# A recurrent core on one Trainium2 core: sample heads in pairs on both halves of the partitions, prompt chunk maps by halves of rows

**Profiler page.** The page is one execution under the profiler, slowest core; times in us unless marked ns, Lnnn a source line. Parts: engine busy times, 40 slices in busy tenths (PEclk is TensorE's granted clock), DMA queues, the critical chain, the costliest instruction groups (busy, mean ns, idle before and its releaser), DMA issues. The chain is left out here.

```text
span 2815.9 us, 34250 instructions
## 1 busy us (share of the span) xinstructions
PE 2583.5 (92%) x13680; PEld 1442.8 (51%) x13680; DVE 748.5 (27%) x1366; ACT 454.5 (16%) x899; POOL 177.2 (6%) x180
## 2 busy tenths in 40 slices
PE   7999998999988888988699797799999999999996
PEld 4656765555554766766544555444333433443332
DVE  1045702122113635545420211211111121111112
ACT  2121023333323312112100212000000000000001
POOL 0000003011010122223000000000000000000000
PEclk9999999999998869779799986899999999999998
DMA  5512353777762101000244215399999999999996
GB/s 176 165 60 90 120 163 110 273 247 272 266 222 76 64 8 24 1 16 14 106 155 149 91 60 190 135 420 407 392 406 404 391 405 405 403 393 389 405 420 243
DMA packets 198788, 615.14 MB, mean 218 GB/s; under 512 B 37566, under 2 KB 113149, under 8 KB 147501
## 3 DMA queue, kind: packets, MB, share of 16 engines
q1 hardware_dynamic: 186045, 572.78, 53.2%
q0 software_dynamic: 10272, 35.96, 3.9%
q10 hardware_dynamic: 2320, 4.23, 0.4%
HBM read 600.66 MB, written 15.01 MB: 219 GB/s over the span
## 5 line engine op out<-in xcount | busy, mean ns | idle before, releaser
L360 PE MATMUL bank<-ht,w 128*128 128x320 f32 (+1 forms) x1888 | 566.3, 441 | 3.7 <-PEq L237 2.6
L2481 PE MATMUL bank<-wexp,fr 128*64 128x512 f32 x2048 | 445.7, 593 | 1.5 <-DVE fr L2392 1.5
L360 PEld LDWEIGHTS bank<-ht,w 128*128 128x128 f32 (+1 forms) x1888 | 342.0, 192 | 140.5 <-issue 29.5
L2481 PEld LDWEIGHTS bank<-wexp,fr 128*64 128x64 f32 x2048 | 149.1, 137 | 282.8 <-issue 281.5
L2534 PE MATMUL bank<-wexp,ut 128*64 128x512 f32 x1024 | 223.5, 594 | 11.4 <-ACT ut L2444 11.0
L2399 DVE TENSOR_TENSOR x<-x,bank 128x512 f32<-128x512 f32 x160 | 110.0, 688 | 376.4 <-PE bank L2493 368.4
L2534 PEld LDWEIGHTS bank<-wexp,ut 128*64 128x64 f32 x1024 | 72.0, 137 | 152.5 <-issue 136.5
L2461 PE MATMUL bank<-oh,hn 128*128 128x256 f32 x512 | 129.4, 396 | 8.2 <-DVE oh L2385 6.8
L1082 PE MATMUL bank<-work,fr 128*128 128x512 f32 x256 | 116.4, 614 | 6.7 <-DMA work<-in_w_out 5.7
L2493 PE MATMUL bank<-ys,sg 128*128 128x512 f32 x256 | 115.8, 606 | 2.0 <-ACT sg L2434 2.0
L2461 PEld LDWEIGHTS bank<-oh,hn 128*128 128x128 f32 x512 | 93.1, 192 | 46.3 <-issue 27.3
(11 more groups left out here) (403 smaller groups left out, 2686.7 us busy)
## 6 DMA issues: line engine op xcount, KB each, us to landing
wexp<-in_w_e SPq DMA_DIRECT2D x384, 1024.0 KB, 12.2
w<-in_w_in SPq DMA_DIRECT2D x29, 2048.0 KB, 8.6
work<-in_cache_k SPq DMA_DIRECT2D x64, 512.0 KB, 5.4
x<-in_cache_v POOLq DMA_DIRECT2D x64, 512.0 KB, 5.7
work<-in_w_out SPq DMA_DIRECT2D x4, 2048.0 KB, 19.1
work<-in_w_out SPq DMA_DIRECT2D x2, 4096.0 KB, 13.2
work<-in_w_cq SPq DMA_DIRECT2D x1, 4096.0 KB, 13.8
ckk<-in_cache_mem_k SPq DMA_DIRECT2D x8, 512.0 KB, 7.7
```

The lines of the kernel that those rows point to most:

```text
L360: ins = e.matmul(self.bank[self.bank_no[n]][:width, 0:TOK], self.w[:, c % 2, k, j:j + width], self.ht[:, k, :], start=(k == 0), stop=(k == ...
L2481: ins = e.matmul(half(bank[u // 4], a_), xg[buf][:, kk, P * h + SLOTS * a_:P * h + SLOTS * a_ + SLOTS], w[:, u % RING, a_, DE * k:DE * k + ...
```

**Timings so far.**

| what | us |
|---|---|
| median of three runs | 2816.4 (2814.28 to 2817.8) |
| profiled execution, its time | 2817.6 |
| its span in the trace | 2815.9 |
| the core in it, first turn to the next block's first matmul | 966.56 to 1388.30, 421.7 |
| two sample quads of the first eight heads / of the second | 62.6 / 72.8 |
| the eight prompt quads together | 256.5 |
| the tail | 29.9 |

**Computes.**

```python
def step(S, inp):
    r_t, k_t, v_t, kk_t, a_t, w_t = inp
    sa = jnp.einsum('bhij,bhj->bhi', S, -kk_t)
    S = S * w_t[:, :, None, :] + sa[..., None] * (kk_t * a_t)[:, :, None, :] + v_t[..., None] * k_t[:, :, None, :]
    return S, jnp.einsum('bhij,bhj->bhi', S, r_t)
```

**Change tried.** For the sample tile the four-head quads become one quad of eight heads per group. The two heads of a feature pair stand on the two halves of the partitions, and each matmul comes twice: rows 0 to 63 into output partitions 0 to 63, and rows 64 to 127 into 64 to 127, of the same bank (`each`, r = 0 and 1). The turns to token-major become plain matmuls with half of the identity. MAP and ADD need two passes through their banks (`b`). For the prompt tiles MAP and ADD are split by halves of rows: rows 0 to 63 hold chunks 0 to 3 and rows 64 to 127 chunks 4 to 7, so each half needs only 4 x 64 = 256 columns (`E = 4`), and goes to its own bank (`MAPB[r]`, `ADDB[r]`). The spread operands shrink with it. `places` gives a sample quad two places at each of its eight spots. Parts that only follow in indices are left out here.

```diff
+    em4 = p[:, None] // CP % 4 == np.arange(4)[None, :]
+    em8 = p[:, None] % SS // CS == np.arange(8)[None, :]
...
+    tms, bxs, vxs = view(wf, 10240, 4, 4, HD), view(xf, 0, 4, 8, HD), view(xf, 2048, 4, 8, HD)
...
-    E = 8
+    E = 4
...
     def quads():
+        k = 0
         for gi, (hg, ti) in enumerate(GROUPS):
             t0, m = TILES[ti]
-            for q in range(2):
-                yield 2 * gi + q, gi, hg, ti, t0, m, q, 4 * hg + 2 * q
+            for q in range(1 if ti == 2 else 2):
+                yield k, 2 * gi + q, gi, hg, ti, t0, m, q, 4 * hg + 2 * q
+                k += 1
...
+    def places(ti, q, spot):
+        return (2 * spot, 2 * spot + 1) if ti == 2 else (8 * q + spot,)
...
+                if ti == 2:
+                    em = cw("em8").unsqueeze(2).to_broadcast([P, 8, HD])
+                    for dst, col in ((bxs, 1), (vxs, 3)):
+                        for v_ in range(4):
+                            ins = g.tensor_tensor(dst[:, v_, :, :], tms[:, v_, col, :].unsqueeze(1).to_broadcast([P, 8, HD]), em, ALU.mult)
...
+                em = cw("em4").unsqueeze(2).to_broadcast([P, E, P])
                 for dst, col in ((bx, 1), (vx, 3)):
                     for p_ in range(2):
-                        g.tensor_tensor(dst[:m, p_, 0:E, :], tm[:m, p_, col, :].unsqueeze(1).to_broadcast([m, E, P]),
-                                        em.to_broadcast([m, E, P]), ALU.mult).then_inc(bv_spread, 1)
+                        g.tensor_tensor(dst[:, p_, 0:E, :], tm[:, p_, col, :].unsqueeze(1).to_broadcast([P, E, P]), em, ALU.mult).then_inc(bv_spread, 1)
...
+                for i in range(2 if ti == 2 else 0):
+                    v.wait_ge(ab_made, 6 * k + 2 * i + 2)
+                    v.tensor_tensor((ab, ak)[i][:, :, :, 0:m], bank[2 + 2 * i][:, :].rearrange("s (h a t) -> s h a t", h=4, a=2),
+                                    two.unsqueeze(1).to_broadcast([P, 4, 2, m]), ALU.mult).then_inc(ab_read, 2)
...
+                ne = E if ti < 2 else 8
+                em = cw("em4" if ti < 2 else "em8").unsqueeze(2).to_broadcast([P, ne, HD])
                 for h in range(4):
-                    v.tensor_tensor(wx[:m, h, 0:E, :], xx[:m, h, HD:P].unsqueeze(1).to_broadcast([m, E, HD]), em, ALU.mult).then_inc(w_spread, 1)
+                    v.tensor_tensor(wx[:, h, 0:ne, :], xx[:, h, HD:P].unsqueeze(1).to_broadcast([P, ne, HD]), em, ALU.mult).then_inc(w_spread, 1)
...
+                            for p_ in (2 * b, 2 * b + 1):
+                                for r in (0, 1):
+                                    c = HD * (4 * (p_ % 2) + i)
+                                    ins = e.matmul(half(bank[b][:, c:c + HD], r), half(src[:, hp + p_, tok], r), half(ident, r)[:, HD * r:HD * r + HD],
+                                                   start=True, stop=True)
...
+                            for r in (0, 1):
+                                ins = e.matmul(half(bank[2 + 2 * i][:, 2 * m * h:2 * m * (h + 1)], r), half(src[:, hp + h, tok], r),
+                                               half(ar[:, :, hp + h, tok], r), start=True, stop=True)
...
+                def each(out, lhs, rhs):
+                    if ti < 2:
+                        return e.matmul(out, lhs, rhs, start=True, stop=True)
+                    e.matmul(half(out, 0), half(lhs, 0), half(rhs, 0), start=True, stop=True)
+                    return e.matmul(half(out, 1), half(lhs, 1), half(rhs, 1), start=True, stop=True)
...
-                for h in range(4):
-                    ins = e.matmul(half(bank[MAPB[h // 2]][:, :], h), xx[:m, h, 0:HD], bx[:m, h // 2, :, cols(h)], start=True, stop=True)
-                ins.then_inc(map_made, 1)
+                if ti < 2:
+                    for p_ in range(2):
                         for h in (2 * p_, 2 * p_ + 1):
+                            for r in (0, 1):
+                                ins = e.matmul(half(bank[MAPB[r]][:, 4 * HD * p_:4 * HD * (p_ + 1)], h), half(xx[:, h, 0:HD], r),
+                                               half(bx[:, p_, 0:E, cols(h)], r), start=True, stop=True)
+                    ins.then_inc(map_made, 1)
...
+                else:
+                    for b in range(2):
+                        if b:
+                            e.wait_ge(map_read, f0 + 1)
+                        for p_ in (2 * b, 2 * b + 1):
+                            ins = each(bank[MAPB[p_ % 2]][:, :], xx[:, p_, 0:HD], bxs[:, p_, :, :])
+                        ins.then_inc(map_made, 1)
+                        if b:
+                            e.wait_ge(add_read, f0 + 1)
...
+                            e.wait_ge(w_spread, 4 * k + 4)
```

More of the change, by code:

```diff
@@ L858, in _ @@
[L858 to L863, removed]
+                for place in places(ti, q, 4) + places(ti, q, 5):
+                    chain(gi, place)
+                for f in range(f0, f0 + (2 if ti == 2 else 1)):
+                    a.wait_ge(map_made, f + 1)
+                    for i in range(2):
+                        ins = a.activation(taken(mts, f, ti, i), bank[MAPB[i]][:, :].rearrange("p (a b j) -> p a b j", a=(8 if ti == 2 else 2), j=HD), ACT.Copy)
+                    ins.then_inc(map_read, 1)
@@ L864, in _ @@
+                for place in places(ti, q, 6) + places(ti, q, 7):
+                    chain(gi, place)
             for place in range(16):
@@ L943, in _ @@
[L943 to L946, removed]
+                    v.tensor_tensor(wx[:, h, 0:ne, :], xx[:, h, HD:P].unsqueeze(1).to_broadcast([P, ne, HD]), em, ALU.mult).then_inc(w_spread, 1)
+                for place in places(ti, q, 5):
+                    chain(gi, place)
@@ L947, in _ @@
+                v.wait_ge(add_read, f0 + nf)
+                v.wait_ge(qy_read, 2 * f0 + 2 * nf)
             for place in range(16):
@@ L1011, in _ @@
+                    if ti == 2:
+                        ins.then_inc(ab_made, 2)
+                if k:
+                    e.wait_ge(qy_read, 2 * f0)
+                e.wait_ge(tm_read, 2 * k + 2)
+                for h in range(4):
+                    if ti < 2:
+                        ins = e.matmul(bank[(6, 1)[h % 2]][:, (h // 2) * m:(h // 2 + 1) * m], half(ar[:, 0, hp + h // 2, tok], h),
+                                       half(t4[:, hp + h // 2, tok], h), start=True, stop=True)
                         if h >= 2:
@@ L1021, in _ @@
-                chain(gi, 8 * q)
-                vh = lambda h: tm[:m, h // 2, 3, HD * (h % 2):HD * (h % 2) + HD]
+                    else:
+                        for r in (0, 1):
+                            ins = e.matmul(half(bank[6][:, m * h:m * (h + 1)], r), half(ar[:, 0, hp + h, tok], r), half(t4[:, hp + h, tok], r),
+                                           start=True, stop=True)
+                if ti == 2:
+                    ins.then_inc(ab_made, 2)
+                for place in places(ti, q, 0):
+                    chain(gi, place)
@@ L1043, in _ @@
                         for h in range(4):
-                            ins = e.matmul(bank[SQB[it][1]][:m, h * m:(h + 1) * m], up(h), lo(h), start=True, stop=True)
+                            ins = each(bank[SQB[it][1]][:, h * m:(h + 1) * m], up(h), lo(h))
                         ins.then_inc(sq_made, 1)
-                    chain(gi, 8 * q + it + 1)
+                    for place in places(ti, q, it + 1):
+                        chain(gi, place)
                 e.wait_ge(x_added, 4 * k + 4)
@@ L1069, in _ @@
                 ins.then_inc(qy_made, 1)
-                chain(gi, 8 * q + 7)
+                for place in places(ti, q, 7):
+                    chain(gi, place)
             for place in range(16):
```

170 lines of the change are left out of this document (103 added, 67 removed).

**Predicted.** The core was taken as bound by TensorE (busy 87 to 92% in its quads), hiding no transfer; gains 68 + 18.6 + 4 = 91 us off 2817.6 give 2726.6, less 1.2 above the median, so 2725 us; range 2706 to 2769.

**Effect.** The edit saved 2.8% of the run time.

The changed kernel takes 2735.0 us (median of four runs, 2731.44 to 2739.92), the kernel before 2815.4 beside it: a ratio of 0.9715, 95% interval 0.9703 to 0.9726. The forecast was 2725.

A forecast was written before the change was run, and what follows sets the result against it.

The forecast's parts named there:

- The sample groups at full clock: Core's two sample groups: new eight-head quads run at full clock, first 16.1 to 18 plus 12.9 us; 68 us gained.
- The rival at half clock: Sample quads stay at half clock, gaining 33 us instead of 68; total time 2764 us; chance 0.19.
- The prompt quads: Eight prompt quads: split maps and sums run on four array quarters at once, gaining 18.6 us, bounds 0 and 21.6.
- the rival with two at a time: Prompt quads: array quarters run only two at a time, so the row split gains nothing; time 2744 us; chance 0.12.
- The 0.45 us taken off each quad that carries a sample chain: Four prompt quads: a state load ahead of the spread on DVE was to cost 0.45 us of each quad's gain.
- The full clock that the sample quads leave behind: Two prompt quads that follow a sample group start at full instead of half clock; 4 us for both.
- One bank for both halves: Sample quads: rival that row halves writing one bank do not overlap, 90 us a quad, time 2852 us; chance 0.03.
- Two readings: Profile readings in the core: TensorE busy 87 to 92% of quads; AB at half clock 0.86 ns, two at a time.
- So what the core loses or gains shows in full in the time.: Whole core: it hides no transfer that something later waits for, so its gain was to show fully in the time.
- The total of 91: Whole kernel: sum of the three gains in the core, 68 + 18.6 + 4 us, off the profiled 2817.6 us.
- the 7.6 that I took: POOL in a sample quad: eight spreads of 512 columns take about 7.6 us, over 5 us before the maps need them.

The follow-up runs named there:

- e5: Kernel before plus an unused 512-column matmul on rows 64 to 127 beside each pair of maps and sums in the first sample group; 2813.6 us.
- e4: Prompt part of the change alone: maps and sums split by halves of rows, sample quads of four heads as before; 2796.05 us, ratio 0.9921.
- e3: Sample part of the change alone: two quads of eight heads for four of four, prompt maps and sums whole as before; 2741.9 us, ratio 0.9736.
- e1: Changed kernel plus 16 unused 8x8 matmuls (64 more instructions) behind the core's last matmul; 2720.0 us, 0.9645 of the kernel before.
- e2: Kernel before plus 12 unused 8x8 matmuls (48 instructions) behind the core's last matmul; 2831.62 us, ratio 1.0052.
- e7: Changed kernel plus 64 unused 8x8 matmuls (256 instructions, one whole block of code) behind the core's last matmul; 2739.2 us, timed once.
- e8: Changed kernel plus 4 unused 8x8 matmuls (16 instructions) behind the core's last matmul; 2716.3 us, timed once.

**Why the prediction was right, and where not.**

**The sample groups at full clock** were the main term: 68 predicted, 33.3 + 38.2 = 71.5 measured. Up to the maps the first quad took 982.15 - 965.54 = 16.6 us (16.1 to 18), from there 12.7 (12.9). The rival at half clock is out, and e5 bears the reason out: with matmuls on the other half of the rows beside them, the same operations of the old sample quad reach full clock. That it is the rows as such, and not more work in the array, is not shown.

**The prompt quads**: 18.6 predicted, 22.0 in e4. Four quarters do run at once; the rival with two at a time is out. The 0.45 us taken off each quad that carries a sample chain was not there: such a quad takes 34.68 us in e3 and 31.93 in the changed kernel, both at a clock of 1.00, so 2.75 less.

**The full clock that the sample quads leave behind** was put at 4 us and is too small: e3 measures 10.7. I counted only the two quads that begin behind a sample group. Other prompt quads of before, too, had stretches at half clock (0.94 to 0.95 over a quad, about 1.6 us each), which e3 does not have. The changed kernel has some (0.94 in the quad of 26.86 us; e4 runs that quad, at 1.00, in 25.31), and its eight prompt quads gain 27.5 us together, which with the 71.5 of the sample groups is the core's 99.0. What sets these short falls is open; they come and go between kernels.

**One bank for both halves** was no obstacle: pairs of 512 columns in one bank every 0.43 us. The Trainium skill ("TensorEngine Tiling (Array Packing)", Gotcha 1: PSUM Pressure) says that different row tiles cannot access one bank at the same time; the trace of the changed kernel does not agree: L1091 and L1092 start 0.01 us apart.

**Two readings** were loose, and nothing hangs on either. TensorE's busy share was put at 87 to 92% of the quads, but three prompt quads of before have 83 to 86% (30.21 of 36.24 us above is one). And the AB whose price was read starts at 969.28 and the clock rises from 969.8 on the earlier trace rows; the AB ahead of it, from 968.38 to 969.28 at half clock, takes 0.88 ns a column and record, so two at a time stands.

**The step that failed** is the sentence "So what the core loses or gains shows in full in the time." I looked for work that overlaps the core, and there is none; the stretch behind it is unchanged to 0.02 us. What I did not ask is what the change does to the place of later code. It cost 13.9 us, 14 of every 100 that the core gained: 99.0 - 13.9 = 85.1 against the span's 86.1. Without it the time would have been about 2720 (e1). The total of 91 for a measured 80 is therefore near for a poor reason, since 8 us too little in the core and 14 too few losses partly cancel.

The Trainium skill states the ground for this stall ("Runtime: NRT & Kernel Launch", Instruction fetch mechanics): code comes in 16 KiB blocks of 256 instructions, ahead in sequence, and "Branching breaks sequential prefetch." The trace agrees with that, by the idle time of 1.8 to 2.7 us at the jump in every kernel here. That a second, longer one follows if the target lies close to the end of its block is not stated there; e2, e7 and e8 show it.

**What to carry to other kernels.**

Where half a tile leaves half of the array's rows idle, put a second one there: here it ran beside the first, in the same bank too, and the clock was full there and at the start of what followed. After any change in the length of an engine's program, compare the blocks that were not touched, and look for idle times on "issue" behind the jumps of loops. A loop in which TensorE works without a break loses every such stall for good, and here some time at half clock behind it; a few unused instructions ahead of the loop can move the target.

**What was not expected of the hardware.**

The second block of code behind a jump comes 5.6 to 6.2 us after the first in all ten kernels, however soon it is needed; why so late is open.

A stall is dearer than its length: two of 5.2 us cost 13.9. The rest is TensorE's clock. The first stall in the changed kernel and the 10 us behind it (columns as in the earlier trace rows):

```profile
2072.12:2077.39 5.27, 0.02 (x2) 0.00 (x1) 1.92 (x2) 0.44 (x1) 0.00 (x0) 0.74 1.01 415
2077.39:2087.39 10.00, 10.00 (x38) 3.20 (x40) 0.00 (x0) 0.00 (x0) 0.00 (x0) 0.80 0.69 265
```

The granted clock fell while the engine stood still, and it was 0.50 (1.2 GHz) up to 2081 us, though the engine worked without a pause again from 2077.39. So the 64 records of L2582 behind the stall take 15.97 us, for 14.02 behind the jump in the kernel before. Twice 5.2 us of idle time and twice 1.95 us for the half clock, less 0.5 us by which the idle times at the jumps themselves are shorter, make 13.8 of the 13.9. In e2 the stalls are shorter by 2.2 us in sum and the block is no shorter: there the clock was 0.50 from 2172 to 2182 us.

The weights are not what holds the loop up: over all of it TensorE's matmuls waited 0.8 us for them in the changed kernel and 0.7 in the one before. Their stream falls (360 GB/s from 2050 to 2150 us, for 409 in the 100 us before) because TensorE frees their slots later, behind the stall and not in it: the DMA engines' share is 1.01 in the stall and 0.69 in the 10 us behind it.

VectorE's steps slow down beside POOL's spreads. In the second sample quad the timeline of VectorE shows

```profile
1108.39 0.42 DVE L923 TENSOR_TENSOR t<-sta,ends 128x256 f32<-128x256 f32 x1
...
1113.42 1.24 DVE L923 TENSOR_TENSOR t<-sta,ends 128x256 f32<-128x256 f32 x1
...
1120.31 0.42 DVE L923 TENSOR_TENSOR t<-sta,ends 128x256 f32<-128x256 f32 x1
```

and POOL's

```profile
1111.33 8.77 POOL L830 TENSOR_TENSOR x<-work,cm 128x512 f32<-128x512 f32 x8 [23.75 <-ACT work L862]
```

The same operation takes 1.24 us from 1113.42 and 0.42 before 1111.33 and after 1120.10, the start and the end of the spreads. It reads two operands from SBUF; L930, of the same size but with one operand from a PSUM bank, takes 0.42 us at 1115.87 too, in the middle of the spreads. The spreads themselves, at 8.77 us, are longer than the 7.6 that I took.
